# A third pair of PSUM banks for the up products, gate copies between two silus, and the second tile's slices on VectorE, in a kernel of eleven chained sub-layers

**Profile.** How to read it: one execution, slowest core, us unless ns; L and a number is a source line. 1 busy time by engine, 2 the same in 40 slices (tenths; PEclk the granted TensorE clock), 3 DMA queues, 4 the chain that set the end, 5 groups by cost and what they waited for, 6 DMA issues and landing times.

```text
span 2095.2 us, 27981 instructions
## 1 busy us (share of the span) xinstructions
PE 2023.2 (97%) x10549; PEld 1648.6 (79%) x10549; DVE 1380.2 (66%) x1936; ACT 972.2 (46%) x1475; POOL 89.6 (4%) x121
## 2 busy tenths in 40 slices
PE   6999999999999999999999999999999999999999
PEld 3888897787878888568777886688888888977877
DVE  3868798777967776658765765867455335856444
ACT  4444535344644545664354546943222323665442
POOL 2000000000100000310000000010000001100000
PEclk8999999999999998999999999999999999999999
DMA  9887877978877885647845321034434231416553
GB/s 345 291 311 275 290 274 263 303 251 312 265 269 254 301 298 173 219 158 265 277 171 181 101 92 50 1 121 146 155 121 163 98 111 61 141 59 215 185 167 118
DMA packets 242217, 411.11 MB, mean 196 GB/s; under 512 B 11996, under 2 KB 181429, under 8 KB 242101
## 3 DMA queue, kind: packets, MB, share of 16 engines
q1 hardware_dynamic: 241504, 409.32, 57.1%
q10 hardware_dynamic: 597, 0.23, 0.0%
HBM read 408.47 MB, written 1.05 MB: 195 GB/s over the span
## 4 chain that ended last, share of the span: by engine, by line
PE 77%; DVE 12%; ACT 4%; issue 3%; DMA 3%; SPq 0%; POOL 0%; DVEq 0%; ACTq 0%
PE bank L2348 26%; PE bank L2471 20%; PE bank L2301 4%; PE bank L2303 4%; PE bank L2302 4%; DVE w_lo L1505 3%; PE bank L2563 2%; PE bank L2565 2%; PE bank L2564 2%; DVE gate_b L1561 1%; PE bank L2362 1%; DMA stage<-in_ffn_w_in 1%; DMA xs<-in_ada_w 1%; DVE mid L1667 1%; PE bank L2253 1%
## 5 line engine op out<-in xcount | busy, mean ns | idle before, releaser
L1505 DVE TENSOR_TENSOR w_lo<-stage,w_hi 128x2048 fp32r<-128x2048 f32 x255 | 581.7, 2289 | 400.1 <-ACT w_hi L933 399.9
L933 ACT CAST w_hi<-stage 128x2048 fp32r<-128x2048 f32 x255 | 486.2, 1909 | 554.0 <-PE bank L2471 202.8
L2348 PE MATMUL bank<-w_hi,h_hi 128*128 128x512 f32 x880 | 349.6, 400 | 10.3 <-DVE silu_t L2085 5.8
L2348 PE MATMUL bank<-w_lo,h_hi 128*128 128x512 f32 x880 | 342.5, 392 | 0.0
L2471 PE MATMUL bank<-w_hi,h_hi 128*128 128x512 f32 x776 | 244.8, 392 | 9.3 <-issue 7.4
L2471 PE MATMUL bank<-w_lo,h_hi 128*128 128x512 f32 x776 | 242.5, 389 | 0.0
L2471 PE MATMUL bank<-w_hi,h_lo 128*128 128x512 f32 x776 | 242.3, 389 | 0.0
L2348 PE MATMUL bank<-w_hi,h_lo 128*128 128x512 f32 x880 | 237.7, 392 | 2.4 <-DVE h_lo L1675 2.4
L1561 DVE SCALAR_TENSOR_TENSOR gate_b<-ada,cond,gate_b 128x1024 f32<-128x1024 f32 x182 | 231.8, 1283 | 5.5
L2301 PE MATMUL bank<-h_hi,w_hi 128*128 128x512 f32 (+1 forms) x616 | 209.2, 340 | 0.0
L2303 PE MATMUL bank<-h_hi,w_lo 128*128 128x512 f32 (+1 forms) x616 | 208.3, 338 | 0.0
(11 more groups left out here) (280 smaller groups left out, 2540.7 us busy)
## 6 DMA issues: line engine op xcount, KB each, us to landing
ada<-in_ada_w SPq DMA_DIRECT2D x114, 1024.0 KB, 5.5
stage<-in_ffn_w_in SPq DMA_DIRECT2D x176, 512.0 KB, 7.9
stage<-in_ffn_w_out SPq DMA_DIRECT2D x44, 1024.0 KB, 5.0
stage<-in_ffn_w_gu SPq DMA_DIRECT2D x22, 1024.0 KB, 7.8
stage<-in_ffn_w_down SPq DMA_DIRECT2D x22, 1024.0 KB, 4.9
stage<-in_ffn_w_gu SPq DMA_DIRECT2D x44, 512.0 KB, 4.8
stage<-in_a_w_in SPq DMA_DIRECT2D x12, 1024.0 KB, 6.9
stage<-in_diff_w_in SPq DMA_DIRECT2D x12, 1024.0 KB, 5.2
```

The costliest lines, as they stand in the source:

```text
L933: a.copy(w_hi[:, s, :], stage[:, s, :]).then_inc(hi_done, 1)
L1505: v.tensor_tensor(w_lo[:, s, :], stage[:, s, :], w_hi[:, s, :].bitcast(F32), ALU.subtract).then_inc(lo_done, 1)
L2348: ins = m.matmul(dst[:, :], (h_lo if lo_ else h_hi)[:, r:r + P], wx[:, slot, kk * 2 * WCOL:(kk + 1) * 2 * WCOL], start=start and n == 0 an ...
```

**Timings so far.**

| | us |
|---|---|
| median of 3 runs | 2097.41 |
| lowest and highest run | 2096.57, 2101.69 |
| the profiled execution | 2096.96 |
| its span, first to last instruction | 2095.2 |

**Task.**

```python
def first_block(...):
    for layer in range(DEPTH):                      # DEPTH = 2
        if layer == n_a:
            kv_cmp, kv_slc, kv_win = build_shared_kv(x, c, ...)
        mod = (jax.nn.silu(c) @ ada_w[layer] + ada_b[layer]).reshape(B, 3, 3, D)
        g = norm_g[layer]
        h = modulate_pre(x, g[0, 0], mod[:, 0, 0], mod[:, 0, 1])
        y = swiglu_ffn(h, ffn_w_in[layer, 0], ffn_w_out[layer, 0])
        x = gated_post_add(x, y, g[0, 1], mod[:, 0, 2], 0.5)
        ...                                         # conv mixer or NSA attention
        y = swiglu_ffn(h, ffn_w_in[layer, 1], ffn_w_out[layer, 1])
        x = gated_post_add(x, y, g[2, 1], mod[:, 2, 2], 0.5)

def swiglu_ffn(h, w_in, w_out):                     # 1024 -> 2 x 2816 -> 1024
    g, u = jnp.split(h @ w_in, 2, axis=-1)
    return (jax.nn.silu(g) * u) @ w_out

def second_block(x, c, ctx, c_ctx, ...):
    for i in range(DEPTH):
        h = modulate(rmsnorm(x, norm1_g[i]), sh1, sc1)
        ...                                         # differential attention, then GQA
        x = x + g1 * y
        x = x + g2 * swiglu(modulate(rmsnorm(x, norm2_g[i]), sh2, sc2), ffn_w_gu[i], ffn_w_down[i])
```

**Patch.** Five things are done. `token_bank` has three pairs, (0, 2), (1, 3) and (5, 6), taken in turn by the step's number, so that a step waits for the multiplies of three steps before; step 10's turn goes to bank 0 instead of 1. Since the column vectors are summed in bank 5, step 2 of each block of three waits for `ada_col`. In step 10 the two gate copies stand between the two silus. Into subs 2, 6 and 10 ScalarE casts all high parts of the second tile, and VectorE makes all its slices, in natural order: five, then the low parts of the first four, then three. In sub 4, which has work of the keys and values in its first steps, a product and a turn take other places, and one ScalarE multiply replaces two.

```diff
         def token_bank(s, j, i, tt):
             if j == 0 and i is None and tt and s["xb"] == 0:
                 return bank[6]
-            return bank[2 * tt + (j in (1, 9))]
+            return bank[((0, 2), (1, 3), (5, 6))[j % 3][tt]]

         def turned_bank(j):
-            return bank[1 if j == FC // 2 - 1 else 7]
+            return bank[0 if j == FC // 2 - 1 else 7]

         def slices(s):
-            return [4, 5, 6, 7, 0, 1, 2, 3] if tight(s) else list(range(KC))
+            return [4, 5, 6, 7, 0, 1, 2, 3] if tight(s) and not by_token(s) else list(range(KC))
...
                     for k0, n in groups(s, 1):
                         if k0 == 4:
                             split(nu + 1)
-                        if k0 < 4:
-                            hi_turned(s, k0, n)
-                        else:
-                            hi(s, k0, n, 1)
+                        hi(s, k0, n, 1)
...
-                    a.mul(kcT[0:64, :], bank[6][0:64, 0:NB], 0.5)
-                    a.mul(kcT[64:128, :], bank[5][64:128, 0:NB], 0.5)
+                    a.mul(kcT[:, :], bank[4][:, 256:256 + NB], 0.5)
...
                             a.activation(silu_t[:, tt, 0:T], token_bank(s, j, i, tt)[:, 0:T], ACT.Silu).then_inc(silu_done, 1)
-                        if after_kv(s) and i is None and j < 3:
-                            cmp_act(j)
+                            if tt == 0 and j == 10:
+                                gate(s, tag, 0)
+                            if after_kv(s) and i is None and (j, tt) in ((0, 1), (1, 0), (2, 1)):
+                                cmp_act(j)
...
-                if s["kind"] in ("ffn", "conv"):
+                if s["kind"] in ("ffn", "conv") and not by_token(s):
                     for k in range(s["Td"] // 256):
                         gate(s, tag, k)
...
-                if tight(s) and tt == 1 and k < 4:
+                if tight(s) and not by_token(s) and tt == 1 and k < 4:
                     dve.wait_ge(act_s, t.at((tag, "hi", 2, 1)))
...
                 if n_prev and by_token(s):
-                    for f in one[8:16]:
+                    for f in one[8:13]:
                         f()
                     lo_half(s, 0)
+                    for f in one[13:16]:
+                        f()
                     split(nu + 1)
                     lo_half(s, 4)
...
                         dst = token_bank(s, j, i, tt)
-                        last = {0: j - 1, 1: j - 3, 2: j - 2, 9: j - 2, 10: j - 2}[j]
+                        last = 0 if j == 2 and i is None and tt else j - 3
                         if part == 0 and (i is not None or last >= 0):
                             pe.wait_ge(nat_done, 2 * (s["nat"] + last) + tt + 1 + k)
+                        if part == 0 and tt == 0 and j == 2:
+                            own = 0 if i is None else i if s["dv"] else 1
+                            pe.wait_ge(ada_col, rv(s["v"]) + own)
+                            if after_kv(s) and i is None:
+                                pe.wait_ge(act_s, t.at("cmp_gT"))
...
-                                        {(1, 1): (cmp_turn,)}, {(1, 0): (cmp_second,)})[j]
+                                        {(1, 0): (cmp_turn,)}, {(1, 0): (cmp_second,)})[j]
...
                         if has_vec(s, i) and not s["dv"]:
+                            if by_token(s):
+                                pe.wait_ge(nat_done, 2 * (s["nat"] + 2) + 1)
                             vec_sum(s["v"], i)
```

More of the change, by code:

```diff
@@ L2621, in cmp_second @@
                     for hc in range(2):
-                        m.matmul(bank[6 - half][64 * half:64 * half + 64, 0:NB], w2[:, hc, :], gT[:, hc, 0:NB],
+                        m.matmul(bank[4][64 * half:64 * half + 64, 256:256 + NB], w2[:, hc, :], gT[:, hc, 0:NB],
                                  start=(hc == 0), stop=(hc == 1), tile_position=(0, 64 * half))
```

**After the run.** Run time went down by 0.84%.

The changed kernel takes 2077.28 us (median of 5 runs, 2075.26 to 2083.74) against 2096.57 us of the kernel before (5 runs, 2094.63 to 2101.69). The ratio is 0.9916, 95% interval 0.9892 to 0.9940, so between 13 and 23 us faster, and "faster by more than 0.3%" holds over the whole interval. Forecast were 2082 and the range 2076 to 2091; the range of the forecast's own case, 2078 to 2086, was missed by 0.7. The profiled execution spans 2075.2 us, 20.0 less than before, where the working came to 15.0.

A forecast was written before the change was run, and what follows sets the result against it. TensorE, busy 97% of the span, was taken as the bound, so only stops and the clock could pay. From 2096.96 us, -8.2 - 8.2 + 0.4 + 2.4 - 1.4 = -15.0 gave 2082, range 2076 to 2091.

The forecast's parts named there:

- Gates (A): Gate copies between step 10's silus: `down` no longer waits for ScalarE, five stops of 1.65 us gone, -8.2 us.
- Trips (B): Three pairs of banks: step 0 of a trip no longer waits for the previous trip's multiplies, -8.2 us before +0.4.
- give-back: Sub 2, turn at 453.35: the stage runs ahead but its weights come no earlier, so multiplies are late, +0.4 us.
- the turn needs the second multiply at 415.25: Sub 2, third trip: second multiply ends at 415.25, plus 0.05 for release; the turn came at 417.86, so 2.55 us gained.
- Column waits (C): Step 2 of subs 2 and 6, first trip: TensorE waits for VectorE's column additions, 2 x 1.2 = +2.4 us.
- Boundaries (D): Boundaries into subs 2, 6 and 10: second tile's low products stop waiting, 3 x 0.6 less 0.4, -1.4 us.
- The 0.4 charged in sub 2 for a later `w_lo` split: Boundary into sub 2: ScalarE's w_hi split ends later, so VectorE's split follows 0.3 to 0.4 us later.
- the most that the bounds allowed: Whole kernel: largest gain 8.2 + 8.2 + 2.9 = 19.3 us with no column wait, giving 2078.
- R1: Rival, subs 2 and 6: weights set the pace and take back the trips' gain, 4.4 us, so 2086; chance 0.17.
- R2: Rival: the boundary pays in full and the column wait hides, -2.4 - 1.5, so 2078; chance 0.10.
- R3: Rival: turn stays behind both multiplies, or gate copies make `down`'s turn late; 2090; chance 0.08.
- R4: Rival: cycling three bank pairs drops the clock in five stages' three trips, 15 x 1.7 = 25.5 us, 2107; chance 0.03.

The follow-up runs named there:

- the one beside the next three: The changed kernel run again without edit, in a later session beside three other kernels; ratio 0.9912 (0.9888 to 0.9936) to the kernel before.

**Why the prediction was right.**

**Gates (A)** were right in size and mechanism: 8.2 forecast, 8.5 in the ledger, 8.2 alone. The cover of the turn in `down` came out at 0.86 where 0.9 was worked out.

**Trips (B)** were right in sum, -7.8 with the give-back forecast and -8.2 in the ledger, but only one of the two large places was. Sub 6 gave 3.65 for 3.6, including the clock. Sub 2 gave 1.9 for 2.55: the second multiply does not keep its old time, since its w_lo split follows a weight that comes later relative to TensorE, and the turn waits 0.64 us. The step that failed there is "the turn needs the second multiply at 415.25", taken over unchanged from the trace of before while the stage had been moved ahead. With the banks alone, and with all but the boundary part, the place gave 2.3, so most of the shortfall comes from the boundary part. That the sum held is partly luck: a stall of a turn in sub 6 (0.9), which was not in the sum, went in this profile, but brought only 0.2 in the one beside the next three. The give-back at step 8 of sub 2 was 0.41 for 0.4 (0.75 and 0.25 in the two later profiles).

**Column waits (C)** bound where they were forecast, 1.42 each instead of 1.2: the sum left out the restart, 0.2, which stood only in its upper bound. Both experiments on it, taking the wait away and lengthening it, moved the turn by what the stop says, the longer one with the clock's price on top.

**Boundaries (D)**: -1.4 was forecast and -1.8 stands in the ledger, but this nearness is luck, and the term is mis-sized: undoing it costs 1.05 in sub 10, nothing in sub 6 against the kernel run beside it, and wins 0.96 in sub 2. The 0.4 charged in sub 2 for a later `w_lo` split did not come either: ScalarE's split of `w_hi` does start 0.3 later against the start of the stage, but VectorE's begins at 342.61 instead of 346.43, 3.8 earlier, where the stage starts 3.7 earlier. In subs 2 and 6 the working stopped at the w_lo products; it did not follow the stage on to the next thing that waits for VectorE, the vector sum of step 1 and, in sub 2, the multiplies of the trips.

**The total**: -15.0 by the working, -15.7 in the changed places of the first profile, -17.6 by the ratio (0.9916 of 2096.57) with 13 to 23 as its interval. The stated range held, but not for the reason given: 2077.3 lies below 2078, the most that the bounds allowed without any column wait, and the column waits came in full. What kept it inside are the 2 us that were left for the uncertainty of one run. The terms explain 0.7 of the 4.7 us between forecast and median; where the rest lies is open, as said above.

**Rivals.** By the sign that the prediction set for it, a turn that waits more than 0.5 us for a multiply, R1 is there in sub 2 (0.64 and 0.69). Its price there is 1.1 us (0.7 at the third trip and 0.4 at step 8), not 4.4 in the two subs. R2 gave a time, 2078, nearer to the measured one than the forecast, and is out all the same: the column waits did not hide and the boundary did not pay in full. R3 is out by the rows above. R4 did not happen: PEclk was 1.00 in sub 2's whole up phase also with three pairs of banks:

```profile
336.00:472.00 136.00, 133.37 (x626) 108.34 (x622) 103.29 (x96) 61.98 (x68) 1.30 (x1) 1.00 0.82 278
```

It is 1.00 in the other four up phases, too, in each of the three profiles of the changed kernel, but for sub 0's first 6 us, where the kernel before has it low as well. The change's own stops of 1.17 us were followed by the lower clock in none of the five profiles that have them. So cycling through three pairs of banks, without stops between the groups, did not bring the clock down here.

**What to carry to other kernels.**

A stop between two groups of matmuls is worth its length to the end time only up to the next thing that waits for the same late engine: follow the stage to that place (here the turn and the vector sum) before booking the gain. A freed bank is not free if something else is summed in it; the order in which the other engine drains that sum decides, and moving two 0.1-us additions ahead of two multiplies was worth 1.2 us in each of the two stages that had the wait. Compare several profiles of one kernel before you book a stretch outside the change as part of it: a stretch of some 210 us without an edit came out up to 6.7 us apart.

**What the runs showed of the hardware.**

A stop of TensorE costs more than its length when the clock falls with it. It fell in sub 6's third trip after stops of 1.96 (kernel before), 2.42 (gate copies alone) and 1.96 us (boundaries alone), products then at 0.43 us instead of 0.23, and during the stops of 6.39 us with the additions made late, where twelve products took 4.86 us instead of 2.72.

It does not always fall. In sub 2's third trip PEclk stayed at 1.00 after stops of 2.61, 2.80 and 3.09 us in the same three kernels, though these are longer. The stop of 1.47 us at the end of sub 6's `down` was followed by the lower clock in one of the changed kernel's three profiles and not in the other two, nor in the kernel before. So neither the length of a stop nor its place in the program decides alone, and no run here shows what does.
